# Layer beginnings by tiles: x on semaphores of its own, the latent panel first, the last dense down panels tile by tile

### What is the reference?

```python
for i in range(DEPTH):                                   # 2 layers, x is 256 x 1024 float32
    h = rms_norm(x, mix_norm_g[i])
    proj = h @ w_in[i]
    p_ssd, p_sgu, p_mla, p_gate = jnp.split(proj, [IN_SSD, IN_SSD + IN_SGU, IN_SSD + IN_SGU + IN_MLA], axis=-1)
    y_ssd = ssd_branch(p_ssd, ...)                       # conv over x/B/C, dt from 16 columns, chunked scan
    y_sgu = sgu_branch(p_sgu, ...)
    y_mla = mla_branch(p_mla, ...)                       # p_mla is the latent, 416 columns
    g_ssd, g_sgu, g_mla = jnp.split(jax.nn.sigmoid(p_gate), N_BRANCH, axis=-1)
    merged = g_ssd * (y_ssd @ w_br_ssd[i]) + g_sgu * (y_sgu @ w_br_sgu[i]) + g_mla * (y_mla @ w_br_mla[i])
    x = x + merged @ w_out[i]
    h = rms_norm(x, ffn_norm_g[i])
    if i % 2 == 0:
        x = x + swiglu(h, ffn_w_gate[j], ffn_w_up[j], ffn_w_down[j])          # dense, width 2816
    else:
        x = x + moe_ffn(h, router_w[j], moe_w_gate[j], moe_w_up[j], moe_w_down[j])  # top 2 of 8
return x
```

### What does the change do?

In layer 0 x is loaded by tiles, each with its own semaphore, and the identity, the rest of the constants and the router weights have theirs; the latent panel comes in four parts, and its sixteen dt columns and eight of the vectors are issued from ScalarE's queue. TensorE runs fourteen dummy matmuls at the start. In both layers root, norm, transposes and split go tile by tile, and the latent panel is the first panel, multiplied for tile 0 and then for tile 1 from high parts in a buffer of its own (`lat_hi`); the transposes of tile 1 stand within tile 0's matmuls, and six dummy matmuls between the tiles. The 36 dummy matmuls of layer 1's beginning go. The last two dense down panels are worked for tile 0 (six pieces) and then for tile 1, with layer 1's first transposes among tile 1's matmuls; the last hidden panel has a buffer of its own (`hid_last`). The dt chain stands before the convolution, the marks of the constants behind the split of layer 0. Ring slots and their counts run on over the layers.

```diff
-    out = [(f"xbc{n}", "in", C_XBC + N * n, N) for n in range(3)]
-    out += [("lat", "in", C_LAT, LAT_DT)]
+    out = [("lat", "in", C_LAT, LAT_DT)]
+    out += [(f"xbc{n}", "in", C_XBC + N * n, N) for n in range(3)]
...
+ALL_USES = (DEPTH - 1) * LAYER_USES + len(PANELS)
+def ring(L, use):
+    return (L * LAYER_USES + use) % RING, (L * LAYER_USES + use) // RING
...
+        lat_hi = over("lat_hi", arena_base, at_k, [4, 14 * 64])
...
+        hid_last = over("hid_last", arena_base, at, [2 * NT, DENSE.widths[-1]])
...
-            if c >= MIXER_HI_SLOTS:
+            if c >= 2 * MIXER_HI_SLOTS:
...
+            hi = (lat_hi[:, r] if name == "lat" else mixer_hi[:, c % MIXER_HI_SLOTS])[:, 0:kc * n].rearrange(
...
+        def hidden(split, i, tiles):
+            if tiles == NT and i == len(split.widths) - 1:
+                return hid_last[:, 0:NT, :], hid_last[:, NT:2 * NT, :]
+            rows_ = hidden_in(i, tiles)
+            return hid_hi[:, rows_, 0:split.widths[i]], hid_lo[:, rows_, 0:split.widths[i]]
...
-            sp.dma_start(x[:], A["x"][0].rearrange("(t p) d -> p t d", p=P)).then_inc(const_in, 16)
-            sp.dma_start(const[:], A["const"]).then_inc(const_in, 16)
-            sp.dma_start(r_w, A["router_w"][0].rearrange("(k p) e -> p k e", p=P)).then_inc(const_in, 16)
+            for t in range(NT):
+                sp.dma_start(x[:, t, :], A["x"][0, t * P:(t + 1) * P, :]).then_inc(x_in[t], 16)
+            sp.dma_start(const[:, 0:P], A["const"][:, 0:P]).then_inc(ident_in, 16)
...
+                        if L:
+                            load_dt(sp, L)
+                        else:
+                            for r in range(3):
+                                own = slice(2 * r, 2 * r + 2)
+                                sp.dma_start(dst[:, own, :], W[src][one, :, own, c:c + width].rearrange(
+                                    "a p k n -> p (a k) n")).then_inc(first_in[r], 16)
+                            own = slice(6, KD)
+                            sp.dma_start(dst[:, own, :], W[src][one, :, own, c:c + width].rearrange(
+                                "a p k n -> p (a k) n")).then_inc(ring_full[s], 16)
+                            return
...
+                load_head_vectors(sp, L)
+                panel(0)
+                if L:
+                    sp.wait_ge(bank_full, (L - 1) * len(JOBS) + JOB["out00"] + 1)
+                else:
+                    panel(1)
+                    sp.dma_start(const[:, P:], A["const"][:, P:]).then_inc(const_in, 16)
...
-                sp.dma_start(sgu_raw, A["sgu_w"][one].rearrange("a g t s -> t (a g) s")).then_inc(small_in, 16)
+                if L:
+                    panel(1)
+                else:
+                    sp.dma_start(r_w, A["router_w"][0].rearrange("(k p) e -> p k e", p=P)).then_inc(router_in, 16)
+                panel(2)
+                if L:
+                    sp.wait_ge(x_made, 4 * L)
...
+                def last_downs_by_tiles(first):
+                    for t in range(tiles):
+                        for c in range(first, len(split.pieces)):
+                            u, at_, n, ends = split.pieces[c]
+                            i, s, j = split.order[u][1], slot_of(u), at_ // D
+                            if t == 0 and at_ == 0:
+                                pe.wait_ge(S["hid_made"], i + 1)
+                            if t == 0:
+                                pe.wait_ge(S["lo_made"], c + 1)
+                            hi, lo = w_hi[:, c % HI_SLOTS, :], w_lo[s][:, at_:at_ + D]
+                            a_hi, a_lo = (a[:, t, j * P:(j + 1) * P] for a in hidden(split, i, tiles))
+                            for half in range(2):
+                                cs_ = slice(half * N, (half + 1) * N)
+                                ends_sum = c == len(split.pieces) - 1
+                                pe.matmul(acc(t, half), a_hi, hi[:, cs_], start=False, stop=False)
+                                pe.matmul(acc(t, half), a_hi, lo[:, cs_], start=False, stop=False)
+                                last = pe.matmul(acc(t, half), a_lo, hi[:, cs_], start=False, stop=ends_sum)
+                            if t == 0 and c == first:
+                                release()
+                            if t == 0 and c == first + 1:
+                                turn_hidden(n_panels - 1)
+                            if t == 0 and c == len(split.pieces) - 1:
+                                last.then_inc(S["first_tile_made"], 1)
+                            if t == tiles - 1:
+                                last.then_inc(S["panel_done" if ends else "piece_used"], 1)
+                                if ends:
+                                    unreleased.append((s, S["panel_done"], u + 1))
+                                elif at_ == 0:
+                                    release()
+                                in_last(c - first)
...
-                            if stop and t + 1 < tiles:
-                                last.then_inc(S["first_tile_made"], 1)
...
-            pe.wait_ge(const_in, 48)
-            pe.wait_ge(setup_done, 4)
-            for L in range(DEPTH):
+            def open_layer(L):
                 layer[id(pe)] = L
                 turn[0] = 0
+                pe.wait_ge(vec_in, L * 192 + 192)
+                done(pe.transpose(bank("vec")[:, 0:P], vec[:, :], ident))
+            def turn_normed(t):
+                passed(pe, ("normed", "second_normed")[t], 1)
+                for hh in range(2):
+                    turn_over(f"ht{t}{hh}", [xn[:, t, c * P:(c + 1) * P] for c in range(4 * hh, 4 * hh + 4)])
+            pe.wait_ge(setup_done, 4)
+            for _ in range(14):
+                pe.matmul(ps[:, bank_of("xbc0"), 0:P], ones, ones, start=True, stop=True)
+            pe.wait_ge(ident_in, 16)
+            open_layer(0)
+            turn_normed(0)
+            for L in range(DEPTH):
...
-                if L:
-                    stay_awake(20, hT_hi[:].rearrange("p k n -> p (k n)"), bank_of("ht00"))
-                for t in range(NT):
-                    passed(pe, ("normed", "second_normed")[t], 1)
-                    for hh in range(2):
-                        turn_over(f"ht{t}{hh}", [xn[:, t, c * P:(c + 1) * P] for c in range(4 * hh, 4 * hh + 4)])
-                if L:
-                    stay_awake(16, yT_hi[:].rearrange("p k n -> p (k n)"), bank_of("xbc0"))
-                passed(pe, "h_lo_made", 4)
+                s, _, width = panel("lat")
+                lat_pieces = []
+                for t in range(NT):
+                    b = bank(f"lat{t}")[:, 0:width]
+                    for r in range(4):
+                        if r % 2 == 0:
+                            passed(pe, "h_lo_made", 2 * t + r // 2 + 1)
+                        if t == 0:
+                            lat_pieces.append(split_piece())
+                        hi, lo = lat_pieces[r]
+                        for j in range(2):
+                            kk = 2 * r + j
+                            a_hi, a_lo = hsplit(kk, t)
+                            pe.matmul(b, a_hi, hi[:, j, :], start=(kk == 0), stop=False)
+                            pe.matmul(b, a_hi, lo[:, j, :], start=False, stop=False)
+                            last = pe.matmul(b, a_lo, hi[:, j, :], start=False, stop=(kk == KD - 1))
+                        if t and r < 3:
+                            last.then_inc(S["mixer_piece_used"], 1)
+                        if t == 0 and r == 0:
+                            release()
+                        if t == 0 and r == 2:
+                            turn_normed(1)
+                    done(last)
+                    if t == 0:
+                        stay_awake(6, lat_hi[:, 0, :], bank_of("xbc0"))
+                unreleased.append((s, bank_full, L * len(JOBS) + JOB["lat1"] + 1))
...
-                project("lat", hsplit)
...
+                    def begin_next(n):
+                        if n == 0:
+                            open_layer(1)
+                        if n == 3:
+                            turn_normed(0)
...
+            act.wait_ge(vec_used, 1)
+            load_dt(act, 0)
+            load_vectors(act, 0, slice(0, 8))
...
+                def round_tile(t):
                     for hh in range(2):
                         given(act, f"ht{t}{hh}")
                         cut = (slice(None), slice(4 * hh, 4 * hh + 4), slice(t * P, (t + 1) * P))
                         act.activation(hT_hi[cut], hT[cut], ACT.Copy).then_inc(S["h_hi_made"], 1)
+                act.activation(small[:, 511:512], small[:, 511:512], ACT.Sqrt)
+                if L:
+                    lead_mixer(2)
+                    root_of(0)
+                    lead_mixer(4)
+                    round_tile(0)
+                    root_of(1)
+                else:
+                    root_of(0)
+                    root_of(1)
+                    lead_mixer(1)
+                    round_tile(0)
```

(142 more changed lines are left out.)

132 lines of the change are left out of this document (54 added, 78 removed).

### What does the profiler show before the change?

The page is one execution under the profiler, slowest core; times in us unless marked ns, Lnnn a source line. Parts: engine busy times, 40 slices in busy tenths (PEclk is TensorE's granted clock), DMA queues, the critical chain, the costliest instruction groups (busy, mean ns, idle before and its releaser), DMA issues.

```text
span 1903.7 us, 23609 instructions
## 1 busy us (share of the span) xinstructions
PE 1869.0 (98%) x9191; PEld 1557.5 (82%) x9191; DVE 1502.4 (79%) x1882; ACT 1271.9 (67%) x1615; POOL 29.5 (2%) x28
## 2 busy tenths in 40 slices
PE   6999999999999999999999999999999999999998
PEld 6778888888889688888888888888888888888787
DVE  6777676654449678575699999999999898998987
ACT  5766475454445765664577777777777777777775
POOL 0000000000000000000000000000000000000000
PEclk9999999999999999999999999999999999999999
DMA  6454415555455444335999999999999999999992
GB/s 219 146 175 163 147 60 192 186 182 178 156 173 178 155 157 153 133 101 215 350 362 376 372 382 370 393 375 378 383 371 393 377 377 382 371 393 379 375 391 85
DMA packets 223443, 509.34 MB, mean 268 GB/s; under 512 B 8966, under 2 KB 15332, under 8 KB 223076
## 3 DMA queue, kind: packets, MB, share of 16 engines
q1 hardware_dynamic: 219636, 495.24, 71.6%
q0 software_dynamic: 3120, 11.54, 2.2%
q10 hardware_dynamic: 576, 1.05, 0.1%
HBM read 500.47 MB, written 7.34 MB: 267 GB/s over the span
## 4 chain that ended last, share of the span: by engine, by line
PE 76%; DVE 3%; ACT 1%; issue 0%; DMA 0%; POOLq 0%; DVEq 0%; PEldq 0%
PE ps L1029 13%; PE ps L1031 12%; PE ps L1030 12%; PE ps L1018 6%; PE ps L1020 6%; PE ps L1019 6%; PE ps L1094 4%; PE ps L1096 4%; PE ps L1095 4%; PE ps L969 2%; PE ps L944 1%; DVE w_lo L1931 1%; PE ps L1161 1%; PE ps L1162 1%; PE ps L1163 1%; PE ps L1322 1%
## 5 line engine op out<-in xcount | busy, mean ns | idle before, releaser
L1931 DVE TENSOR_TENSOR w_lo<-piece,w_hi 128x1024 fp32r<-128x1024 f32 (+1 forms) x742 | 854.6, 1212 | 78.6 <-ACT w_hi L1517 76.1
L1517 ACT ACTIVATE w_hi<-piece 128x1024 fp32r<-128x1024 f32 (+1 forms) x742 | 731.2, 1048 | 68.9 <-PE ps L1020 37.8
L1029 PE MATMUL ps<-w_hi,xg_hi 128*128 128x512 f32 x896 | 354.6, 396 | 1.3 <-POOLq L890 1.1
L1031 PE MATMUL ps<-w_hi,xg_lo 128*128 128x512 f32 x896 | 349.2, 390 | 0.0
L1030 PE MATMUL ps<-w_lo,xg_hi 128*128 128x512 f32 x896 | 348.7, 389 | 0.0
L2016 DVE TENSOR_TENSOR w_lo<-piece,mixer_hi 128x1024 fp32r<-128x1024 f32 (+1 forms) x192 | 228.8, 1214 | 105.4 <-ACT mixer_hi L1571 104.8
L1571 ACT ACTIVATE mixer_hi<-piece 128x1024 fp32r<-128x1024 f32 (+1 forms) x192 | 198.3, 1050 | 139.6 <-PE ps L1096 113.8
L1018 PE MATMUL ps<-w_hi,hid_hi 128*128 128x512 f32 x528 | 207.0, 392 | 1.5 <-DVE hid_lo L1972 1.5
L1020 PE MATMUL ps<-w_hi,hid_lo 128*128 128x512 f32 x528 | 205.7, 390 | 0.0
L1019 PE MATMUL ps<-w_lo,hid_hi 128*128 128x512 f32 x528 | 205.5, 389 | 0.0
L1031 PEld LDWEIGHTS ps<-w_hi,xg_lo 128*128 128x128 f32 x896 | 168.1, 188 | 36.0
(11 more groups left out here) (350 smaller groups left out, 2365.8 us busy)
## 6 DMA issues: line engine op xcount, KB each, us to landing
piece<-in_moe_w_gate SPq DMA_DIRECT2D x56, 2048.0 KB, 9.9
piece<-in_moe_w_up SPq DMA_DIRECT2D x56, 2048.0 KB, 10.0
piece<-in_moe_w_down SPq DMA_DIRECT2D x56, 2048.0 KB, 9.7
piece<-in_w_in SPq DMA_DIRECT2D x30, 2048.0 KB, 9.1
piece<-in_ffn_w_gate SPq DMA_DIRECT2D x5, 2048.0 KB, 7.9
piece<-in_ffn_w_up SPq DMA_DIRECT2D x5, 2048.0 KB, 7.8
piece<-in_ffn_w_down SPq DMA_DIRECT2D x5, 2048.0 KB, 7.7
piece<-in_w_br_ssd SPq DMA_DIRECT2D x4, 2048.0 KB, 7.9
```

Of the source, the lines that this page charges most:

```text
L1029: pe.matmul(b, a_hi, hi[:, cs_], start=(kk == 0), stop=False)
L1031: last = pe.matmul(b, a_lo, hi[:, cs_], start=False, stop=(kk == KD - 1))
L1517: act.activation(hi, slots[s][:, at_:at_ + n], ACT.Copy).then_inc(S["hi_made"], 1)
L1931: dve.tensor_tensor(w_lo[s][:, at_:at_ + n], slots[s][:, at_:at_ + n], hi.bitcast(F32), ALU.subtract).then_inc(S["lo_made"], 1)
```

### How fast was the old version?

| what | value |
|---|---|
| median of three runs | 1904.63 us (1904.59 to 1905.25) |
| profiled execution, its time | 1905.5 us |
| span of the profiled execution | 1903.7 us |
| TensorE (PE) matmul busy | 1869.0 us, 98% |
| TensorE weight load (PEld) busy | 1557.5 us, 82% |
| VectorE (DVE) busy | 1502.4 us, 79% |
| ScalarE (ACT) busy | 1271.9 us, 67% |
| TensorE in the first 40 us | 23.70 us busy, granted clock 0.91 |
| TensorE from 560 to 600 us | 38.52 us busy, granted clock 1.00 |

### Faster or slower?

The kernel now needs 0.54% less time.

The kernel after takes 1894.72 us (median of five runs, 1893.29 to 1894.92) against 1904.63 us; the ratio is 0.9946, with a 95% interval of 0.9931 to 0.9960. By the medians that is 9.9 us, or 0.52%.

The account below looks back on a forecast made before the run. The prediction took TensorE to bound the kernel, busy for 98% of the span. Its terms summed as 1904.6 - 6 (layer 0) - 7.5 (layer 1) + 2 (dt chain) = 1893 us, range 1884 to 1900.

Parts of the forecast that it names:

- Layer 1's beginning, 7.5 us: From 563.6 to 575.3 us: about 11 us of TensorE hole, about 3.5 us of it staying, so 7.5 us won.
- Layer 0's beginning, 6 us: First latent matmul near 13 us; xbc panels start near 26 us against 32.2 to break even, about 6 us won.
- The low clock in layer 0: Before the change, up to 25.53 us, 256-column matmuls take 0.41 us against 0.28 after; loss put at 2.5 us.
- The dt chain, minus 2 us: The dt chain stands on VectorE before the convolution and the xbc splits; 2 us taken off the gain.
- The strongest way to a slower end: Both layers: VectorE held while xbc pieces wait, expert panels' loads delayed by ring slots; ends near 1909 us; slower 0.05.

### Why was the prediction right: layer 1 gave more, layer 0 less, and the two misses cancelled?

The main cause of the measured 9.9 us is the beginning of layer 1, where TensorE used to stand still or run dummy matmuls for 9.5 of the 11.7 us between the last dense down matmul's end and the first projection (563.6 to 575.3 us, less 2.2 us of transposes). With the last six down pieces worked tile by tile, tile 0's sum, norm and transposes lie under 36 matmuls of tile 1, and tile 1's under tile 0's latent matmuls. Of the 10.7 us between the two profiled spans, 8.9 arise between the middle of the dense part and the end of layer 1's opening. With the down pieces worked for both tiles together again the kernel took 1900.6 us, 5.9 us more; with tile 1's transposes put ahead of the latent matmuls it took 1899.74 us, 5.0 us more. Taking the 36 dummy matmuls out of the old kernel made it 2.4 us slower (0.6 to 4.4 by the interval), so their removal is no source of the gain. A smaller part, the 1.48 us that TensorE waited for the last hidden panel before the change, went because that panel is now turned earlier into a buffer of its own; no run took this back alone, and the 5.9 us are without it.

The prediction, 1893 us with a range of 1884 to 1900, held the measured 1894.72. Its terms were a gain of 6 us at layer 0's beginning, 7.5 at layer 1's, and 2 us given back by the dt chain on VectorE. That the forecast came so near is partly luck: by the counts below layer 0 gave 3.3 us less than forecast, layer 1 gave 2.1 us more, and 0.6 us less was given back.

- *Layer 1's beginning, 7.5 us.* Right in its mechanism, too small: of 11 us of hole I left 3.5 us for tile 1's norm and split and for six dummies. What stayed is the dummies' 1.37 us (567.31 to 568.68) and a wait of 0.30 us ahead of the first latent matmul. Counted to the first xbc matmul, with the 9.44 us of latent work that moved ahead of it (twice 4.72, tile 1's part from 568.68 to 573.40) and the 1.80 us from layer 0, it is 575.32 + 9.44 - 1.80 - 573.40 = 9.6 us.
- *Layer 0's beginning, 6 us.* This is the term that was mis-sized most. By the same count, with the 2.5 us that I had estimated for the old low clock, it gave 20.27 + 2.5 + 9.44 - 29.51 = 2.7 us (first xbc matmul before and after). The step that failed is the one that put the first latent matmul near 13 us because "tile 0 needs only half of x": it also needs the gains, whose twelve loads must all land before the vector transpose, and ScalarE, which issues nine loads up to 5.97 us and loads its function table for 1.28 us before it squares anything. The first latent matmul came at 15.59 us. With eight vector loads issued from the sync queue, and ScalarE left with five loads instead of nine, it came at 12.37, xbc began at 25.58 (I had put 26), and the span fell to 1889.0 us. So the estimate holds once those loads are out of the way; what the vectors and ScalarE's issuing are each worth was not tried apart.
- *The low clock in layer 0.* I counted the old loss of 2.5 us as gone. It stayed: the granted clock was 0.50 from 11 to 20 us, over the end of a wait of 3.69 us and a second one of 2.35 us. With the second filled by dummies and the first cut to 2.98 us, layer 0's later work came 1.25 us earlier.
- *The dt chain, minus 2 us.* From the first xbc matmul to the four matmuls of 16 columns that sum the decay (late in each layer's opening) layer 1 took 46.59 us after, and 55.36 - 9.44 = 45.92 before: 0.7 us lost. Layer 0 lost about as much: it gained 2.7 us up to the xbc panels and 2.04 up to those four matmuls. That is about 1.4 us in all. About 0.8 us of it are two waits of TensorE for an xbc remainder (0.38 us at 35.78 and 0.45 us at 579.75), which the kernel before did not have; in the rows VectorE makes these remainders only behind the dt chain, which waits 2.79 us for ScalarE's exponentials and the two table loads (1.28 us each) among them. No run took the dt chain back alone, and what makes up the remaining 0.6 us is open.
- *The strongest way to a slower end*, that the dt chain and the later marks hold VectorE and the turned ring slots delay the expert panels' loads, did not come: VectorE's part is within the 1.4 us above, and the ring slots cost the expert part nothing on balance, as the lead of 10.69 us at the end of layer 1's opening (620 us) is 10.7 us at the end of the kernel.

With the measured terms the sum is 2.7 + 9.6 - 1.4 = 10.9 us, against 10.7 in the spans.

The Trainium skill, on its page "Trainium Kernel Development and Optimization" under "Key Constraints", says that loads issued from several engines only save the sequencer's time of issuing. The trace shows the saving, since the sync queue issued its first weight load at 3.55 us instead of 7.46, and the other side of it: the time was paid by ScalarE, which issued nine loads from 2.21 to 5.97 us while the norm waited for it. No run here tests whether issuing time is all that is saved.

### What carries over to other kernels?

Where a layer's end needs a whole row (a norm) before the next can begin, finish one row tile entirely while the other still has matmuls left: 36 matmuls (8.4 us) and the first transposes hid tile 0's sum, norm, gain and split here, from 551.92 to 560.63 us. Both ends of such a chain had to be interleaved: putting the down pieces back together gave up 5.9 of the 8.9 us won there, and putting tile 1's transposes first gave up 5.0. At a kernel's start look at all that the first product waits for: with x in tiles, the small vectors, and the engine that issued them and loaded its function table only then, were what ended last.

### What did the runs show of the hardware?

A wait on TensorE cost more than its length. After idle stretches of 2.85 to 4.41 us, in all seven traces, the granted clock was at 0.50 (the 1.2 GHz level), and matmuls of 432 columns started 0.36 us apart instead of 0.20; with the second of layer 0's two waits filled by dummy matmuls the clock was back near 1.00 (0.95 from 15 to 17 us) when the latent matmuls began. So 36 dummy matmuls that compute nothing made the old kernel 2.4 us faster (0.6 to 4.4 by the interval).

The granted clock in the windows is no evidence before its first change. The run with 23 dummies at the start and six more behind tile 0's transposes has rows of the same matmul in three stretches (rows, shortest, median and longest in ns, first and last start in us):

```profile
L1163 PE MATMUL ps<-r_w_ones x13: 421/421/582, 1.6 to 4.4; 128*128 128x128 f32 x13
...
L1163 PE MATMUL ps<-r_w_ones x20: 275/275/276, 5.8 to 7.9; 128*128 128x128 f32 x20
...
L1168 PE MATMUL ps<-r_w_ones x8: 421/421/422, 13.4 to 14.9; 128*128 128x128 f32 x8
```

The windows give the first two stretches a granted clock of 1.00 and the third one of 0.50 (13 to 15 us), but the first has the 421 ns of the third. So the dummies began at the lower level, whatever the window says. The page "TensorE: Matmul & The Clock Gate" of the Trainium skill, under "What's actually happening", says that the throttled state is the default; the rows agree.
